# Attention of a two-layer encoder step, reordered by pairs of heads

**Profiler page.** The page is one execution under the profiler, slowest core; times in us unless marked ns, Lnnn a source line. Parts: engine busy times, 40 slices in busy tenths (PEclk is TensorE's granted clock), DMA queues, the critical chain, the costliest instruction groups (busy, mean ns, idle before and its releaser), DMA issues.

```text
span 3397.9 us, 44213 instructions
## 1 busy us (share of the span) xinstructions
PE 2921.0 (86%) x18152; PEld 2668.8 (79%) x18152; DVE 2125.7 (63%) x3582; ACT 1345.2 (40%) x1874; POOL 329.6 (10%) x457
## 2 busy tenths in 40 slices
PE   3998688888888899999799779888888979999996
PEld 2888677777877899999788767777788867888884
DVE  4767566766545443435676656676555358899897
ACT  1343244443333221213233234444233236777773
POOL 3000122321000000000000022231000010000001
PEclk9999787887878999999899878788888879999998
DMA  4321200001222122222122200000222158999995
GB/s 144 106 72 58 53 9 16 9 1 64 87 69 81 63 77 78 82 75 75 57 75 63 62 12 16 16 1 26 76 100 81 57 215 335 389 386 384 392 380 194
DMA packets 219145, 385.29 MB, mean 113 GB/s; under 512 B 34486, under 2 KB 156406, under 8 KB 218944
## 3 DMA queue, kind: packets, MB, share of 16 engines
q1 hardware_dynamic: 202640, 329.80, 27.7%
q0 software_dynamic: 16304, 52.66, 4.4%
HBM read 352.99 MB, written 29.44 MB: 113 GB/s over the span
## 4 chain that ended last, share of the span: by engine, by line
PE 68%; DVE 18%; ACT 7%; issue 4%; POOL 1%; DMA 1%; DVEq 0%; POOLq 0%; ACTq 0%
PE ACC L399 19%; PE ACC L401 18%; PE ACC L400 18%; PE TP L399 2%; PE TP L400 2%; PE TP L401 2%; DVE TR L1490 2%; PE TP L553 2%; DVE XC L1457 1%; DVE WL L1279 1%; PE TP L847 1%; DVE PTL L1307 1%; PE ACC L568 1%; PE TP L573 1%; PE TP L561 1%
## 5 line engine op out<-in xcount | busy, mean ns | idle before, releaser
L399 PE MATMUL ACC<-XH,WH 128*128 128x288 f32 x1984 | 594.5, 300 | 40.4 <-DVE XP L1358 36.8
L401 PE MATMUL ACC<-XH,WL 128*128 128x288 f32 x1984 | 595.6, 300 | 0.0
L400 PE MATMUL ACC<-XL,WH 128*128 128x288 f32 x1984 | 594.0, 299 | 0.0
L1931 DVE TENSOR_TENSOR WL<-MW,WH 128x2048 fp32r<-128x2048 f32 x192 | 436.9, 2290 | 78.0 <-ACT WH L1213 78.0
L900 ACT ACTIVATE WH<-RAW 128x2048 fp32r<-128x2048 f32 (+1 forms) x129 | 238.0, 1845 | 536.1 <-PE ACC L401 528.2
L1213 ACT ACTIVATE WH<-MW 128x2048 fp32r<-128x2048 f32 x192 | 368.0, 1918 | 146.8 <-PE ACC L401 93.1
L399 PEld LDWEIGHTS ACC<-XH,WH 128*128 128x128 f32 x1984 | 379.4, 191 | 43.8 <-DVE WL L1279 43.5
L400 PEld LDWEIGHTS ACC<-XL,WH 128*128 128x128 f32 x1984 | 380.0, 192 | 0.0
L401 PEld LDWEIGHTS ACC<-XH,WL 128*128 128x128 f32 x1984 | 378.3, 191 | 0.0
L1279 DVE TENSOR_TENSOR WL<-RAW,WH 128x2048 fp32r<-128x2048 f32 (+1 forms) x129 | 284.2, 2203 | 108.4 <-ACT WH L900 108.1
L399 PE MATMUL ACC<-YH,WH 128*128 128x288 f32 x864 | 261.8, 303 | 25.3 <-DVE YL L1805 14.5
(11 more groups left out here) (488 smaller groups left out, 6634.2 us busy)
## 6 DMA issues: line engine op xcount, KB each, us to landing
MW<-in_moe_w_dram SPq DMA_DIRECT2D x192, 1024.0 KB, 7.6
RAW<-in_w_in_dram SPq DMA_DIRECT2D x36, 1024.0 KB
RAW<-in_ffn_w_dram SPq DMA_DIRECT2D x30, 1024.0 KB
dispatched<-ZT POOLq DMA_DIRECT2D x4, 2048.0 KB, 17.8
RAW<-in_w_out_dram SPq DMA_DIRECT2D x8, 1024.0 KB
RAW<-in_w_mk_dram SPq DMA_DIRECT2D x8, 1024.0 KB
RAW<-in_w_mv_dram SPq DMA_DIRECT2D x8, 1024.0 KB
RAW<-in_w_mq_dram SPq DMA_DIRECT2D x8, 1024.0 KB
```

What stands on the lines that cost most here:

```text
L399: nc.tensor.matmul(out, a[0], b[0], start=first, stop=False)
L400: nc.tensor.matmul(out, a[0], b[1], start=False, stop=False)
L401: return nc.tensor.matmul(out, a[1], b[0], start=False, stop=last)
L1931: v.tensor_tensor(low, MW[raw_place(PLACE[key])][:].rearrange("p j n -> p (j n)"), high.bitcast(F32), ALU.subtract)\
```

**Old kernel.**

| what | value |
|---|---|
| time, median of 3 runs | 3394.44 us |
| time of the profiled execution | 3399.62 us |
| span of the profile | 3397.9 us |
| PE busy | 2921.0 us (86%), 18152 matmuls |
| DVE busy | 2125.7 us (63%), 3582 instructions |
| ACT busy | 1345.2 us (40%), 1874 instructions |
| POOL busy | 329.6 us (10%), 457 instructions |
| chain that ended last | PE 68%, DVE 18%, ACT 7%, issue 4% |
| mean granted clock of TensorE | 0.89 |

**Computes.**

```python
q = (rms_norm(c_q, q_lat_norm[l]) @ w_uq[l]).reshape(B, L, N_HEADS, QK_DIM)
q = jnp.concatenate([q[..., :NOPE_DIM], apply_rope(q[..., NOPE_DIM:], pos)], axis=-1)
q = rms_norm(q, q_head_norm[l])
k_nope = (ckv_all @ w_uk[l]).reshape(B, T, N_HEADS, NOPE_DIM)
k = jnp.concatenate([k_nope, jnp.broadcast_to(kr_all[:, :, None, :], (B, T, N_HEADS, ROPE_DIM))], axis=-1)
k = rms_norm(k, k_head_norm[l])
v = (ckv_all @ w_uv[l]).reshape(B, T, N_HEADS, V_DIM)
att_out = blocked_attention(q, k, v, pos, k_pos).reshape(B, L, N_HEADS * V_DIM)
mixed = jax.nn.sigmoid(g_rec) * rec_out + jax.nn.sigmoid(g_att) * att_out
```

**Modification.** Heads are done in pairs, and the program's order on PE, ACT and DVE is written anew around a pair. Keys, values and queries of pair p+1 are made during pair p. The mean squares of both heads' queries go to one bank and get one inverse root. The division of the second half of the probabilities goes from DVE to ACT. The output of a head is multiplied with its gate as it leaves PSUM; before, it was copied out and multiplied afterwards. A second buffer for the split queries and one for their squares are laid over memory that is free in this stage. Each PSUM bank has its own counter (`a_free0`, `a_free1`, `b_free0` to `b_free3`), and a table gives each use of a bank its number. The instructions of the matmuls themselves are the same. The core of the diff:

```diff
+PAIRS = N_HEADS // 2
+
+
+def attention_order():
+
+    a = [("kv", 0, g) for g in range(3)] + [("q", 0), ("q", 1)]
+    b = [("qs", 0)] + [("kt", 0, n) for n in range(3)]
+    for p in range(PAIRS):
+        even, odd, more = 2 * p, 2 * p + 1, p + 1 < PAIRS
+        a += [("s01", even), ("s23", even)]
+        a += [("kv", p + 1, g) for g in range(3)] if more else []
+        a += [("s01", odd), ("s23", odd)]
+        a += [("q", even + 2), ("q", odd + 2)] if more else []
+        b += [("kt", odd, n) for n in range(3)]
+        b += [("t", even, n) for n in range(4)] + [("pv", even, n) for n in range(2)]
+        b += [("t", odd, n) for n in range(4)]
+        b += [("qs", p + 1)] + [("kt", even + 2, n) for n in range(3)] if more else []
+        b += [("pv", odd, n) for n in range(2)]
+    return {k: n for n, k in enumerate(a)}, {k: n for n, k in enumerate(b)}
+
+
+A_AT, B_AT = attention_order()
+
+
 def unit3(ap):
 
...
-        QTH, QTL = put("QTH", [P, T], F32R), put("QTL", [P, T], F32R)
+        QT = [(put("QTH0", [P, T], F32R), put("QTL0", [P, T], F32R)),
+              tuple(at(name, [P, T], F32R, WL0 + 4 * (k * UNIT + UA)) for k, name in enumerate(("QTH1", "QTL1")))]
...
-        QSQ = put("QSQ", [P, T])
+        QSQ = [put("QSQ0", [P, T]), at("QSQ1", [P, T], F32, WL0 - 4 * (UNIT - UA))]
...
+                def bank_a(name):
+
+                    n = layer * len(A_AT) + A_AT[name]
+                    if n >= 2:
+                        pe.wait_ge(free_a(n), n // 2)
+                    return ACC[:, n % 2]
+
...
+                def query_squares(pair):
+                    bank = bank_b(("qs", pair))
+                    for j in range(2):
+                        pe.wait_ge(s["q_sq"], layer * N_HEADS + 2 * pair + j + 1)
+                        for tt in range(TT):
+                            mm = nc.tensor.matmul(bank[0:rows(tt), j * TT + tt:j * TT + tt + 1], QSQ[j][0:QK, tt * P:tt * P + rows(tt)],
+                                                  ones[0:QK, 0:1], start=True, stop=True)
+                    mm.then_inc(s["b_ready"], 1)
+
+                def scores(head):
+
+                    qh, ql = QT[head % 2]
+
+                    def prompt(bank, h, tt):
+                        cols, n = slice(tt * P, (tt + 1) * P), (tt + 1) * P
+                        product(bank[:, h, 0:n], (qh[:, cols], ql[:, cols]), (KTH[:, 0:n], KTL[:, 0:n]), True, False)
+                        return nc.tensor.matmul(bank[:, h, n - P:n], MK[0:1, 0:P], MK[0:1, P:2 * P], start=False, stop=True)
...
+                pe.wait_ge(s["acc_free"], t.last("acc", 2))
+                wq, wkv = attention_weights()
+                keys_and_values(wkv, 0, (0, 1, 2))
+                queries(wq, 0)
+                queries(wq, 1)
+                query_squares(0)
                 turn_keys(0)
-                query_squares()
-
-                w = attend(0, w, first=True)
-                for i in t.loop(3, **PER["att", "pe"]):
-                    for pair in range(2):
-                        w = attend(0, attend(1, w))
-                w = attend(0, attend(1, w), last=True)
-                attend(1, w, last=True)
-                pe.wait_ge(s["tp_free"], t.last("tp", 4))
-                weighted_values(1)
+                for p in range(PAIRS):
+                    even, odd, more = 2 * p, 2 * p + 1, p + 1 < PAIRS
+                    scores(even)
+                    turn_keys(odd)
+                    if more:
+                        wq, wkv = attention_weights()
+                        keys_and_values(wkv, p + 1, (0, 1))
+                    turn_first(even)
+                    turn_second(even)
+                    if more:
+                        keys_and_values(wkv, p + 1, (2,))
+                    scores(odd)
+                    weighted_values(even)
+                    if more:
...
+                def keys_high(head):
+                    high(("kt", head, 0), lambda b: [(KTH[:, 0:SEQ], b)])
+                    high(("kt", head, 1), lambda b: [(KTH[:, SEQ:SEQ + 448], b[:, 0:448])])
+                    high(("kt", head, 2), lambda b: [(KTH[:, SEQ + 448:KEYS], b[:, 0:P])])
+
+                def first_high(head):
...
+                    n = layer * len(A_AT) + A_AT[name]
+                    bank, q0 = ACC[:, n % 2], 24 + 16 * (name[1] % 2)
                     act.wait_ge(s["s_max"], t.next("s_max").n)
-                    for out, h, at0, n, tt, total in parts:
+                    for out, h, at0, width, tt, total in parts:
                         r = NEW if tt == 4 else P
-                        ins_ = fn(out, bank[0:r, h, at0:at0 + n], ACT.Exp, bias=sm[0:r, 8 + tt:9 + tt],
-                                  scale=sm[0:r, 24 + tt:25 + tt], accum_out=sm[0:r, total:total + 1])
-                    ins_.then_inc(s["p_exp"], 1)
+                        ins_ = fn(out, bank[0:r, h, at0:at0 + width], ACT.Exp, bias=sm[0:r, 8 + tt:9 + tt],
+                                  scale=sm[0:r, q0 + tt:q0 + tt + 1], accum_out=sm[0:r, total:total + 1])
+                    ins_.then_inc(free_a(n), 1)
+
+                def softmax(head):
+                    exponentials(("s01", head), [(P01[0], 0, 0, P, 0, 16), (P01[1], 1, 0, 2 * P, 1, 17),
+                                                 (P0[:, 0:3 * P], 0, P, 3 * P, 4, 20), (P0[:, 3 * P:T], 1, 2 * P, T - 3 * P, 4, 21)])
+                    exponentials(("s23", head), [(P23[0][:], 0, 0, 3 * P, 2, 18), (P23[1][:], 1, 0, 4 * P, 3, 19)])
+
+                def divided(head):
+                    act.wait_ge(s["r23"], layer * N_HEADS + head + 1)
+                    fn(P23[0][:], P23[0][:], ACT.Copy, scale=sm[:, 34:35])
+                    fn(P23[1][:], P23[1][:], ACT.Copy, scale=sm[:, 35:36]).then_inc(s["p23"], 1)
 
                 def mixed_high(tile):
-                    act.wait_ge(s["mix_sum"], t.next("mix_sum").n)
...
-                                      (PTH[:, 1:5:3, :], b[:, P:3 * P].rearrange("p (a b) -> p a b", a=2))])
-                    if following:
-                        t.skip("tp", 1)
-                    turned(lambda b: [(PSH[0:NEW, 0, :], b[0:NEW, 0:NEW]),
-                                      (PSH[:, 1:TT, :], b[:, NEW:TT * NEW].rearrange("p (a b) -> p a b", a=4))])
-                    if tile is not None:
-                        mixed_high(tile)
-                    if head == 0 and not last:
-                        keys_out()
-                    turned(lambda b: [(PTH[:, 2:9:3, :], b[:, 0:3 * P].rearrange("p (a b) -> p a b", a=3))])
-                    turned(lambda b: [(PTH[:, 3:13:3, :], b.rearrange("p (a b) -> p a b", a=4))])
-                    if head == 1 and following:
-                        keys_high()
-                    if head == 1 and split and not last:
-                        split_high(split)
-
-                act.wait_ge(s["acc_ready"], t.last("acc", 1))
+                    act.wait_ge(s["mix_sum"], PAIRS * layer + tile + 1)
+                    fn(YH[:, tile, :], AO[:], ACT.Copy, scale=0.25).then_inc(s["mix_hi"], 1)
+
+                act.wait_ge(s["acc_ready"], t.last("acc"))
                 split_high(UA)
                 act.wait_ge(s["keys_clear"], layer + 1)
-                keys_out(first=True)
-                queries_high()
-                keys_high()
-                t.skip("tp", 1)
-                attend(0, first=True)
-                for i in t.loop(3, **PER["att", "act"]):
-                    for pair in range(2):
-                        attend(1)
-                        attend(0, tile=i * 2 + pair)
-                attend(1, split=0)
-                attend(0, tile=6, last=True)
...
+                def queries_scaled(head):
+                    n = layer * len(A_AT) + A_AT["q", head]
+                    a2 = lambda ap: ap.rearrange("p (a b) -> p a b", a=2)
+                    if head:
+                        dve.wait_ge(s["q_lo"], layer * N_HEADS + head)
+                    dve.wait_ge(s["q_sq"], layer * N_HEADS + head + 1)
+                    v.tensor_tensor(a2(SQ[:]), halves(ACC[:, n % 2]), a2(RSTD[:]), ALU.mult).then_inc(free_a(n), 1)
+
+                def queries_low(head):
+                    dve.wait_ge(s["q_hi"], layer * N_HEADS + head + 1)
+                    high, low = QT[head % 2]
+                    v.tensor_tensor(low[:], SQ[:], high[:].bitcast(F32), ALU.subtract).then_inc(s["q_lo"], 1)
...
+                def query_scales(pair):
+
+                    n = layer * len(B_AT) + B_AT["qs", pair]
+                    dve.wait_ge(s["b_ready"], n + 1)
+                    bank = TP[:, n % 4, 0:2 * TT].rearrange("p (j t) -> p j t", j=2)
+                    means = nwt[:, 0, 0:2 * TT].rearrange("p (j t) -> p j t", j=2)
+                    v.tensor_scalar(means[:, :, 0:4], bank[:, :, 0:4], 1.0 / QK, EPS, ALU.mult, ALU.add)
+                    v.tensor_scalar(means[0:NEW, :, 4:5], bank[0:NEW, :, 4:5], 1.0 / QK, EPS, ALU.mult, ALU.add).then_inc(free_b(n), 1)
```

(192 more changed lines are left out.)

269 lines of the change are left out of this document (113 added, 156 removed).

**Predicted.** The prediction took TensorE in program order to bound the head loops. Waits 3.2 plus clock 3.5 us a pair gave 107 us for 16 pairs, less about 5: 3394 - 102 = 3292 us, 8 in 10 between 3225 and 3365.

**Effect.** Faster: a run takes 4.7% less time than it did.

The kernel after takes 3240.57 us (median of 4 runs, 3234.46 to 3247.03) against 3399.04 us before, measured beside it: a ratio of 0.9533, 95% interval 0.9503 to 0.9563, or 158 us less. The forecast of 3292 us, with a range of 3225 to 3365 us, had the side right and was 51 us too high. The profiled executions took 3399.62 and 3247.03 us, 153 us apart; what follows splits that difference.

What follows compares the result with a forecast made beforehand.

Steps and rivals of the forecast that it cites:

- Step 1: Two head loops: TensorE in program order binds; of 421 us about 61 are idle, up to 84 lost to clock.
- Step 2: Attention pairs: half of TensorE's 6.4 us of waits a pair goes, 3.2 us, though the order adds new waits.
- Step 3: In front of the scores: queries made a pair ahead take the query chain off the 20.5 us wait; VectorE is lightened.
- Step 4: Attention pairs: shorter gaps win back a third of the 10.5 us of lost clock a pair, 3.5 us.
- The way to the other side: Within a pair: stricter ACT-DVE-PE chain, 2 us waits at four places, pair 54 us, 3417 us; slower chance 0.08.

Runs made afterwards that it cites:

- run 20: Not a follow-up run: the words belong to "it had run 20 matmuls of one column each", TensorE's work for the queries' squares (2.34 us).

**Why the prediction was right on the side and short on the size.**

The change made the kernel 158 us faster, 3240.6 us. The prediction said 3292 us, a gain of 102 us. Its sum had 51 us of idle time, 56 us of clock and 5 us off for the first and last pairs; the profiled executions show 93 us of idle time, 50 us of clock, and 10 us outside the attention stages.

**The main cause is the order of TensorE's work.** The change puts matmuls that depend on nothing recent where TensorE used to wait. With only the next pair's keys and values moved back behind the first turn of probabilities, and every other engine's work unchanged, the kernel took 3340.5 us, 100 us more. With only the odd head's product moved back behind the next scores (and the instructions that serve it on the two other engines) it took 3293.5 us, 53 us more. With VectorE's old work given back and the new order kept, it took 3311.7 us; with the division and the gating taken from VectorE in the old order, 3370.2 us, 29 us less than before. So the new order without the relief is worth 87 us (in which VectorE was still busy 22 us less in layer 0 than before, and that may have a part in it), the relief (without the shared root) in the old order 29 us, and together they give 158 us, 42 us more than their sum. A part of the 42 us can be the shared root, which only the new order allows. The rest fits the waits: with VectorE's old work given back in the new order, TensorE waits 12.1 and 8.1 us in layer 0 for banks that VectorE has not yet emptied, and the relief clears these.

**Step 1, what binds the attention stage: right.** The prediction had it bound by TensorE in program order, with 61 of 421 us idle, most of that in three waits once a pair, and by a clock that is low part of the time. In the trace of the kernel after, all three waits are gone.

**Step 2, the share of the waits that goes: mis-sized, the term that makes up most of the miss.** The prediction put half of the 6.4 us of waits a pair as gone, 3.2 us, or 51 us in 16 pairs. Measured over both attention stages, idle time fell by 46.1 + 47.3 = 93.4 us, 5.8 us a pair. It had charged the new order with new waits, keys behind the scores that need a bank of the exponentials, and turned probabilities that need a bank of a head's output. Both exist, but small: in layer 0 of the kernel after, 2.1 us in 3 waits and 2.9 us in 7.

**Step 3, which part takes the waits away: wrong for the largest.** The prediction named queries made a pair ahead as what takes the query chain off the wait in front of the scores. The chain is still there. Here are VectorE and TensorE in front of an even head's scores, in the kernel before (two instructions of VectorE, then TensorE) and in the kernel after:

```profile
629.24 0.17 DVE L1600 TENSOR_SCALAR sm<-nwt 128x5 f32<-128x5 f32 x1
629.44 1.42 DVE L1307 TENSOR_TENSOR KTL<-TP,KTH 128x512 fp32r<-128x512 f32 x3
630.97 0.45 PE L399 MATMUL ACC<-KTH,QTH 128*128 128x128 f32 x1 [2.87 <-issue]
```

```profile
588.65 0.17 DVE L1709 TENSOR_SCALAR sm<-nwt 128x10 f32<-128x10 f32 x1
588.85 1.42 DVE L1391 TENSOR_TENSOR KTL<-TP,KTH 128x512 fp32r<-128x512 f32 x3
591.94 0.33 PE L433 MATMUL ACC<-KTH,QTH 128*128 128x128 f32 x1
```

In both, the first row is the end of the queries' inverse root, and the keys' low parts follow it at once. Before, TensorE starts the scores 0.1 us after these; in the kernel after, they are done at 590.27 us, while TensorE is still busy with the odd head's product with the values, from 586.71 to 592.00 us. That product fills the wait: with it moved back, and the queries left a pair ahead, the wait comes again with 3.5 us a pair. The prediction did not see this, nor that the next pair's keys and values, which it counted as a new wait, fill the time of the softmax: 48 matmuls that start 0.12 us apart at full clock, 5.8 us. With both moved back and VectorE's relief undone the kernel took 3455.4 us, 54 us more than before, so the queries' place and the bank signals carry no gain without these fills. VectorE's relief, which the prediction named too, does count: without it the new kernel took 71 us more.

**Step 4, the clock: right in size, by a share that no row gave, and its reason holds in part.** The prediction put 3.5 us a pair, 56 us in all, for a clock that stays up when gaps are shorter, a third of what it took as lost to the clock. Busy time of the same matmuls fell by 20.3 + 29.5 = 49.8 us. That the third came out near was luck. And the low stretches do not only stand behind gaps. Windows of 3 us of the kernel after (start:end, length, busy us of PE, PEld, DVE, ACT and POOL, granted clock, DMA share, GB/s):

```profile
582.00:585.00 3.00, 3.00 (x27) 2.97 (x26) 2.92 (x8) 1.70 (x5) 2.97 (x5) 1.00 0.01 3
585.00:588.00 3.00, 3.00 (x17) 2.52 (x17) 2.09 (x10) 1.91 (x4) 0.00 (x0) 0.74 0.00 0
588.00:591.00 3.00, 3.00 (x19) 2.90 (x18) 2.80 (x8) 0.00 (x0) 0.00 (x0) 0.69 0.00 0
591.00:594.00 3.00, 3.00 (x19) 2.43 (x18) 0.23 (x1) 1.26 (x2) 0.62 (x1) 0.88 0.02 5
594.00:597.00 3.00, 3.00 (x11) 2.25 (x10) 1.61 (x7) 0.00 (x0) 2.18 (x2) 0.50 0.00 0
597.00:600.00 3.00, 3.00 (x11) 2.10 (x10) 1.36 (x6) 2.23 (x8) 0.00 (x0) 0.50 0.00 0
```

The clock falls from 1.00 (2.4 GHz) to 0.50 (1.2 GHz) twice, though the profile, which models the ends of matmuls, has TensorE busy 3.00 of 3 us in each of these windows. Ahead of the first fall, from 583.16 us on, it had run 20 matmuls of one column each for the queries' squares (2.34 us) and was in 9 transposes of keys (1.61 us). The first matmul behind them took 0.76 us for 512 columns, where the same product took 0.50 us at full clock. From about 590 us on matmuls take their usual time again, and from about 593.3 us on, within the first scores, they do not. The Trainium skill ("TensorE: Matmul & The Clock Gate", Part 1, What's actually happening) says that the clock has two rates and that a monitor sets them by how busy the engine has been recently. The two rates agree with these rows. The profile's busy time does not tell when they change: here the clock fell while the engine was booked as busy throughout. What the monitor counts was not tried. From kernel to kernel clock and idle time went together on the whole. In layer 0's stage the clock was 0.78 with 103.5 us idle (order and relief undone), 0.79 with 73.1 (before), 0.81 with 54.6 (keys and values moved back) and 0.84 with 27.0 (after), but also 0.84 with 51.4 where the odd head's product stands behind the scores, and 0.87 with 26.2 in layer 1 of the kernel after.

**Outside the sum: 10 us.** The stage behind layer 1's attention was 10.4 us shorter in the profiled execution, with the same work and a clock of 0.93 against 0.92. Its idle time is the same (97.5 and 96.8 us), so nearly all of these 10 us is busy time at a higher clock. They do not follow the parts of the change: with VectorE's relief undone the stage took 1006.2 us, with the keys and values moved back 997.5 us, and in the slowest kernel, with order and relief undone, 991.4 us. Nothing in the runs says why; the prediction had no term for it.

**The way to the other side** was a stricter chain of ScalarE, VectorE and TensorE within a pair, with four waits of 2 us, at 3417 us. Something close to it is what the new structure does without its fills: the kernel with fills and relief taken out took 3455.4 us, with three waits once a pair, of 4.8, 4.0 and 1.9 us in the mean of layer 0.

**What to carry to other kernels.**

When an engine works in program order and idles behind a chain on other engines, list its blocks that depend on nothing recent, with their lengths, and put one of that length behind each start of such a chain; here a block of about 6 us placed behind the scores was worth 100 us, and one of 3.9 us in front of them 53 us. Look at what the next engine in the chain does once the wait is gone: its relief was worth 29 us in the old order (without the shared root) and 71 us in the new one. Take the clock's part from the difference in busy time of the same instructions, apart from idle time.

**What the runs showed of the hardware that was not expected.**

Some of VectorE's instructions on SBUF took up to three times as long while GpSimd worked. The timeline of the kernel before around 599 us, VectorE and GpSimd (start, us, instruction):

```profile
598.11 0.75 DVE L1619 SCALAR_TENSOR_TENSOR AO<-TGA,AO 128x576 f32<-128x576 f32 x1
598.63 1.93 POOL L2100 TENSOR_TENSOR VL<-RAW,VH 128x768 fp32r<-128x768 f32 x1 [23.65 <-ACT VH L1011]
598.90 2.28 DVE L1620 SCALAR_TENSOR_TENSOR AO<-AO,REC 128x576 f32<-128x576 f32 x1
...
2388.40 0.76 DVE L1620 SCALAR_TENSOR_TENSOR AO<-AO,REC 128x576 f32<-128x576 f32 x1
```

The same instruction took 0.76 us at 2388.40, when GpSimd ran nothing, and 2.28 us at 598.90. GpSimd's instruction ended at 598.63 + 1.93 = 600.56 us, 1.66 us after VectorE's began, and VectorE's took 1.52 us longer than usual, about as long. The median of 16 was 2.289 us in the kernel before and 0.752 us in the kernel after, where it no longer falls on that work. The division of P took 1.34 us at 619.62, beside GpSimd's scaling of the keys, and 0.42 us at 642.71, beside nothing. The Trainium skill ("SBUF — State Buffer", Who interferes with whom) says that a VectorE instruction with two SBUF inputs contends with a GpSimd instruction that reads SBUF. This trace agrees, with 2.28 against 0.76 us. The prediction took 1.34 us as what the first part of the division costs VectorE. That was the longest of them; the mean of 16 in layer 0 was 0.82 us, and in the new order, with the division given back to VectorE, 0.42 us. With VectorE's old work given back, its busy time in layer 0's stage was still 22 us lower than before (262.9 against 285.1 us): 10.7 us from the instruction above (16.8 to 6.1 us for 8) and 9.4 us from the two parts of the division (23.8 to 14.4 us). So the new order lightened VectorE also by what it no longer runs beside GpSimd.
